# Two block-diagonal gate tiles fed by stacked 16-row copies, and an attention transpose moved ahead of a projection

**Profiler page.** How to read it: one execution, slowest core, us unless ns; L and a number is a source line. 1 busy time by engine, 2 the same in 40 slices (tenths; PEclk the granted TensorE clock), 3 DMA queues, 4 the chain that set the end, 5 groups by cost and what they waited for, 6 DMA issues and landing times.

```text
span 1625.5 us, 24268 instructions
## 1 busy us (share of the span) xinstructions
PE 1605.9 (99%) x7380; PEld 1327.6 (82%) x7380; DVE 903.0 (56%) x1159; ACT 572.3 (35%) x1078; POOL 1236.0 (76%) x1330
## 2 busy tenths in 40 slices
PE   8999999999999999999999999999999999999997
PEld 6888888888888888888888888888888888788887
DVE  6566536642264666666622479677865558405502
ACT  4687435442235886254422244200001003102100
POOL 4787866777776788777777768688887778877775
PEclk8999999999999999999999999999999999999999
DMA  4445432233344454522333584344422222733632
GB/s 150 133 120 128 127 90 85 75 100 97 94 148 125 121 132 114 158 83 74 88 100 94 149 273 122 100 116 119 119 73 72 71 65 67 244 94 111 218 111 88
DMA packets 121462, 188.86 MB, mean 116 GB/s; under 512 B 13668, under 2 KB 45796, under 8 KB 121380
## 3 DMA queue, kind: packets, MB, share of 16 engines
q1 hardware_dynamic: 97476, 144.03, 32.0%
q10 hardware_dynamic: 23904, 43.79, 8.3%
HBM read 162.73 MB, written 17.56 MB: 111 GB/s over the span
## 4 chain that ended last, share of the span: by engine, by line
PE 92%; DVE 4%; issue 2%; ACT 2%; POOL 0%; DMA 0%; DVEq 0%; POOLq 0%; ACTq 0%
PE ps L872 15%; PE ps L871 15%; PE ps L870 14%; PE ps L1121 8%; PE ps L1123 8%; PE ps L1122 8%; PE ps L1219 4%; PE ps L1220 4%; PE ps L1221 4%; PE ps L943 1%; PE ps L945 1%; PE ps L944 1%; PE ps L1032 1%; DVE rows_r L2297 1%; PE ps L1294 1%
## 5 line engine op out<-in xcount | busy, mean ns | idle before, releaser
L688 POOL TENSOR_TENSOR w_lo<-w_raw,w_hi 128x512 fp32r<-128x512 f32 (+2 forms) x374 | 448.9, 1200 | 31.2
L685 POOL TENSOR_SCALAR w_hi<-w_raw 128x512 fp32r<-128x512 f32 (+2 forms) x374 | 241.5, 646 | 199.0 <-PE ps L872 129.1
L872 PE MATMUL ps<-h_hi,w_lo 128*128 128x512 f32 x672 | 264.5, 394 | 0.0
L871 PE MATMUL ps<-h_lo,w_hi 128*128 128x512 f32 x672 | 263.1, 392 | 0.0
L870 PE MATMUL ps<-h_hi,w_hi 128*128 128x512 f32 x672 | 262.1, 390 | 0.6 <-DVE g_h L1936 0.5
L870 PEld LDWEIGHTS ps<-h_hi,w_hi 128*128 128x128 f32 x672 | 126.3, 188 | 28.3 <-DVE g_h L1936 1.5
L871 PEld LDWEIGHTS ps<-h_lo,w_hi 128*128 128x128 f32 x672 | 126.2, 188 | 28.1
L872 PEld LDWEIGHTS ps<-h_hi,w_lo 128*128 128x128 f32 x672 | 126.4, 188 | 26.0
L1121 PE MATMUL ps<-t,w_hi 128*128 128x512 f32 x352 | 138.7, 394 | 0.6 <-POOL w_lo L763 0.5
L1123 PE MATMUL ps<-t,w_lo 128*128 128x512 f32 x352 | 137.9, 392 | 0.0
L1122 PE MATMUL ps<-t,w_hi 128*128 128x512 f32 x352 | 136.9, 389 | 0.0
(11 more groups left out here) (389 smaller groups left out, 4109.5 us busy)
## 6 DMA issues: line engine op xcount, KB each, us to landing
w_raw<-w_f SPq DMA_DIRECT2D x68, 256.0 KB, 3.2
w_raw<-w_step SPq DMA_DIRECT2D x64, 256.0 KB, 2.8
w_raw<-w_b SPq DMA_DIRECT2D x64, 256.0 KB, 3.1
w_raw<-w_d SPq DMA_DIRECT2D x64, 256.0 KB, 2.7
w_raw<-w_a SPq DMA_DIRECT2D x96, 128.0 KB, 2.1
w_raw<-w_q SPq DMA_DIRECT2D x32, 256.0 KB, 3.2
w_raw<-w_o SPq DMA_DIRECT2D x32, 256.0 KB, 3.1
mix_hl<-uc_hl ACTq DMA_DIRECT2D x24, 256.0 KB, 4.6
```

What stands on the lines that cost most here:

```text
L685: nc.gpsimd.tensor_scalar(w_hi[:, s, w], w_raw[:, s, w], 1.0, 0.0, ALU.mult, ALU.add).then_inc(w_hi_made, 1)
L688: nc.gpsimd.tensor_tensor(w_lo[:, s, w], w_raw[:, s, w], rd(w_hi[:, s, w]), ALU.subtract).then_inc(w_lo_made, 1)
L871: mm(out, w_hi[:, s, w], x_lo, start=False, stop=False)
L872: last = mm(out, w_lo[:, s, w], x_hi, start=False, stop=(k == total - 1))
```

**Old kernel.**

- time, median of 3 (lowest to highest): 1627.27 us (1626.41 to 1629.12)
- the profiled execution: time / span: 1627.33 us / 1625.5 us
- granted TensorE clock, mean: 0.995
- TensorE matmuls: busy, share, count: 1605.9 us, 99%, 7380
- VectorE: 903.0 us, 56%
- ScalarE: 572.3 us, 35%
- GpSimd: 1236.0 us, 76%
- chain that ended last, by engine: PE 92%, DVE 4%, issue 2%, ACT 2%

**Task.**

```python
def rg_lru_branch(u, conv_w, conv_b, w_rg, b_rg, w_ig, b_ig, lru_lambda):
    # u: causal depthwise convolution of width 4, D_RNN = 1280 channels
    ub = u.reshape(B, S, N_LRU_BLOCKS, LRU_BLOCK)          # 16 blocks of 80
    r = sigmoid(einsum("bsnc,ncd->bsnd", ub, w_rg).reshape(B, S, D_RNN) + b_rg)
    i = sigmoid(einsum("bsnc,ncd->bsnd", ub, w_ig).reshape(B, S, D_RNN) + b_ig)
    log_a = -LRU_C * r * softplus(-lru_lambda)
    a = exp(log_a)
    b = sqrt(-expm1(2.0 * log_a)) * (i * u)
    _, h = associative_scan(_lru_combine, (a, b), axis=1)
    return h
...
h = rms_norm(x, norm_pre_mix)
# one projection gives lru_u, lru_y, q, k, v and two merge gates
lru_out = rg_lru_branch(lru_u, ...) * gelu(lru_y)
attn_out = sliding_window_sink_attention(q, k, v, attn_sinks)   # softmax over 128 keys
merged = g_lru * (lru_out @ w_lru_br) + g_attn * (attn_out @ w_attn_br)
x = x + rms_norm(merged @ w_out, norm_post_mix)
x = x + rms_norm(swiglu(rms_norm(x, norm_pre_ffn)), norm_post_ffn)
```

**Patch.** Gate tiles 2 and 7 leave `MIXED`. For them 16 rows of either neighbour are copied four times (high, low, high, low), eight copies a tile in place of two, all into the high-part buffer. The weights of these 16 rows are loaded four times over, by one broadcast DMA for each neighbour; GpSimd puts the low part of the split over the high part in partitions 32 to 63 and 96 to 127, so that one matmul of 128 rows stands where three stood. Besides, in both halves the turn of chunk 0's probabilities comes directly behind chunk 1's scores and ahead of the projection.

```diff
--- before.py
+++ after.py
@@ -70,7 +70,7 @@
 
 
 
-MIXED = (1, 2, 3, 6, 7, 8)
+MIXED = (1, 3, 6, 8)
 
 
 NEAR = {4: (3, P - 32), 5: (6, 0), 9: (8, P - 32)}
@@ -78,9 +78,13 @@
 STACKED = 96
 
 
+BOTH = (2, 7)
+BOTH_ROWS = 16
+
+
 def mix_count(h, j):
     same = range(j % 3, KR, 3)
-    dmas = [2 if i in MIXED else len(STACK) if i in NEAR else 0 for i in same]
+    dmas = [2 if i in MIXED else len(STACK) if i in NEAR else 8 if i in BOTH else 0 for i in same]
     return 16 * (h * sum(dmas) + sum(dmas[:j // 3 + 1]))
 
 GATED = {"step": 0, "tail": 8}
@@ -534,6 +538,15 @@
                                          dram[g, P // 2:P, off:off + P]).then_inc(mix_loaded[s], 16)
                         sp_eng.dma_start(w_raw[:, s, 0:P], dram[g, :, off + P:off + 2 * P])\
                             .then_inc(w_loaded[s], 16)
+                    elif i in BOTH:
+                        for half, r, near in ((slice(0, P // 2), 0, off + 2 * P),
+                                              (slice(P // 2, P), P - BOTH_ROWS, off)):
+                            sp_eng.dma_start(w_raw[half, s, P:2 * P],
+                                             dram[g, r:r + BOTH_ROWS, near:near + P]
+                                             .rearrange("(o r) c -> o r c", o=1)
+                                             .broadcast_to([4, BOTH_ROWS, P])).then_inc(mix_loaded[s], 16)
+                        sp_eng.dma_start(w_raw[:, s, 0:P], dram[g, :, off + P:off + 2 * P])\
+                            .then_inc(w_loaded[s], 16)
                     elif i not in NEAR:
                         sp_eng.dma_start(w_raw[:, s, 0:2 * P], dram[g, :, off:off + 2 * P])\
                             .then_inc(w_loaded[s], 16)
@@ -693,7 +706,14 @@
             def split_gate_lo(n, s, i):
 
                 pool.wait_ge(w_hi_made, n + 1)
-                if i not in NEAR:
+                if i in BOTH:
+                    near, w = slice(P, 2 * P), slice(0, P)
+                    for r in (slice(32, 64), slice(96, P)):
+                        nc.gpsimd.tensor_tensor(w_hi[r, s, near], w_raw[r, s, near],
+                                                rd(w_hi[r, s, near]), ALU.subtract).then_inc(w_stacked, 1)
+                        stacked.append(n)
+                    pool.wait_ge(w_stacked, len(stacked))
+                elif i not in NEAR:
                     w = slice(0, 2 * P)
                 else:
                     r, near, w = slice(64, STACKED), slice(P, 2 * P), slice(0, P)
@@ -710,7 +730,7 @@
                     s, w = b % RING, slice(0, (4 if size == 4 else 2) * P)
                     pool.wait_ge(w_loaded[s], (n // RING + b // RING + 1) * 16)
                     if size < 4 and i:
-                        used[s] += 2 if i in MIXED else 1
+                        used[s] += 2 if i in MIXED or i in BOTH else 1
                         pool.wait_ge(mix_loaded[s], 16 * used[s])
                     pool.wait_ge(blocks_done, n + b - RING + 1)
                     if size == 4 or i not in NEAR:
@@ -917,7 +937,9 @@
                     mm(out, w_hi[:, s, own], own_hi, start=True, stop=False)
                     mm(out, w_hi[:, s, own], own_lo, start=False, stop=False)
                     mm(out, w_lo[:, s, own], own_hi, start=False, stop=False)
-                    if j not in NEAR:
+                    if j in BOTH:
+                        last = mm(out, w_hi[:, s, near], mix_hi[:, j % 3, :], start=False, stop=True)
+                    elif j not in NEAR:
                         near_hi, near_lo = ((mix_hi[:, j % 3, :], mix_lo[:, j % 3, :]) if j else
                                             (uc_hi[:, 1, :], uc_lo[:, 1, :]))
                         mm(out, w_hi[:, s, near], near_hi, start=False, stop=False)
@@ -1068,8 +1090,8 @@
 
                             pe.wait_ge(r_made, KR * (h + 1))
                             pe.wait_ge(i_made, KR * (h + 1))
-                            project(0, n, 0, A_STEP[:4], h_hi, h_lo, inner=lambda: turn_probs(h, 0),
-                                    inner_at=1)
+                            turn_probs(h, 0)
+                            project(0, n, 0, A_STEP[:4], h_hi, h_lo)
                             pe.wait_ge(v_hi_made, 4 * (h + 1))
                             pe.wait_ge(v_lo_made, 4 * (h + 1))
                         else:
@@ -1375,6 +1397,12 @@
                     if to in MIXED:
                         act.dma_start(rd(mix_hl[r, :, to % 3, :]), rd(uc_hl[r, :, j % 4, :]))\
                             .then_inc(mix_made[to % 3], 16)
+                    elif to in BOTH:
+                        r = slice(0, BOTH_ROWS) if to < j else slice(P - BOTH_ROWS, P)
+                        for c in range(4):
+                            row = (0 if to < j else P // 2) + BOTH_ROWS * c
+                            act.dma_start(rd(mix_hi[row:row + BOTH_ROWS, to % 3, :]),
+                                          rd(uc_hl[r, c % 2, j % 4, :])).then_inc(mix_made[to % 3], 16)
                     elif to in NEAR and NEAR[to][0] == j:
                         r = slice(NEAR[to][1], NEAR[to][1] + 32)
                         for row, part in STACK:
```

**Predicted.** TensorE, busy 99% of the span, was taken to bound the kernel. 1627.3 - 3.7 (matmuls) + 9.2 (waits) - 3.0 (turn) = 1629.8, taken as 1629.2 us; range 1623.5 to 1633.

**Effect.** The edit hardly moved the run time (+0.20%).

| | kernel before | kernel after |
|---|---|---|
| time, median of 42 runs each | 1627.13 us | 1630.58 us |
| ratio after / before, 95% interval | | 1.0020 (1.0012 to 1.0027) |
| the profiled execution: time / span | 1627.33 / 1625.5 us | 1630.38 / 1628.6 us |
| TensorE matmuls | 7380 | 7364 |
| granted clock, mean | 0.995 | 0.995 |

The change makes the kernel 0.2% slower: 3.3 us by the ratio, 2.0 to 4.4 us by its interval. Two executions of the kernel after were disturbed and are left out of the ratio (1906.11 us, at a granted clock of 0.784, and 3257.93 us). TensorE's 16 matmuls are gone, and the span is 3.1 us longer all the same.

What follows compares the result with a forecast made beforehand.

Steps and rivals of the forecast that it cites:

- 16 matmuls fewer: Gates of tiles 2 and 7, both halves: two matmuls fewer in each of two gates, 0.23 us each, 3.7 us saved.
- Three more issues behind each of tiles 1, 3, 6 and 8: ScalarE's queue: about 0.65 us per issue; decay, table load, gelu and next convolution start some 1.6 to 1.9 us later.
- TensorE waits 9.2 us for that: Gates behind tiles 1, 3, 6 and 8: the next tile's delayed copy makes TensorE wait 4.6 us a half.
- GpSimd's 16 extra subtractions: Low parts of the split weights on GpSimd: small subtractions of about 0.45 us each, expected to fall into its slack.
- The strongest way to clearly slower: Gates 2 and 7: fourth small copies land only 4.5 us after issue, waits about 1 us each, time 1633 us.
- the earlier turn costs no wait: First attention: probabilities ready at 238.47, before second scores end near 239.6; freed 2.75 us earlier, removing both VectorE waits, 3.0 us.
- copies that might land sooner: Sum of 1629.8 lowered to 1629.2 us, the waits being an upper reading; later copies still in time would give 1622.

**Why the prediction was nearly right, and which step missed.**

The main cause of the outcome: ScalarE's queue takes about 0.61 us to issue one of the new copies of 32 KB (0.67 for one of 256 KB), and the change adds 24 issues. Behind tiles 3, 6 and 8, and in the second half behind tile 1 as well, they no longer fit into the time in which ScalarE waited for VectorE, so the copy behind the next convolution is issued later, lands later, and TensorE waits for it at its tile's gates. Each of the seven gates that waited started 0.09 us after its last copy landed. The kernel went from 1627.13 to 1630.58 us (ratio 1.0020, 1.0012 to 1.0027). With nothing but these issues added to the kernel before (two 64-row copies of tiles 2 and 7 made in four each) it took 1634.07 us against 1627.52. With the whole change and the new copies issued by SyncE's queue it took 1622.69. The forecast gave 0.49 to a change within 0.2% and 0.33 to slower than that; the measured ratio lies on the border of the two.

- 16 matmuls fewer, at 0.23 us each, give 3.7 us. Right: the counts are 7380 and 7364. In the kernel after, the distances from the gates of tiles 2 and 7 to the next gates hold waits in both halves; with the copies issued by SyncE three of the four fell by 0.9 to 1.0 us (13.73 to 12.82 twice, 13.82 to 12.82), and the gate stages gained 3.0 us.
- Three more issues behind each of tiles 1, 3, 6 and 8 start ScalarE's following work 1.6 to 1.9 us later. Right: seen from TensorE's next gates, the decay behind the copies came 1.7 us later in the iterations of tiles 3 and 6 of the first half. Four issues of the new copies took 2.53 us, and the decay behind them, which had waited 1.6 us for VectorE, now came straight after the last issue with 3.35 us of idle put down to the issues.
- TensorE waits 9.2 us for that: in each half 0.3 behind tile 1, 1.5 behind tile 3, 1.5 behind tile 6, 1.3 behind tile 8. Right in sum: the stages of gates (from the first gate matmul of tile 0 to that of tile 9's second gate) grew from 117.47 and 117.77 us to 119.56 and 121.42, 5.7 us net of 3.7 gained, so TensorE stood 9.4. By place, from the distances between the gates of successive tiles: 0.0 and 1.1, 1.1 and 1.6, 1.6 and 1.9, 1.3 and 0.9 us, first and second half. So the halves are 3.9 and 5.5 us and not 4.6 each, and that they add up so closely is partly luck. In the second half 1.2 of the 1.9 us are at tile 5, whose copies are issued ahead of the new ones behind tile 6: that lateness was carried over from the iterations before, which the forecast did not have. The Trainium skill, Perfetto Trace Analysis, What "DMA-bound" means, names the issuing engine's sequencer as one of the things that a kernel can be bound by, its slices being descriptor generation and not the movement of data; this trace agrees, with copies of an eighth of the size (32 for 256 KB) issued in 0.61 for 0.67 us.
- GpSimd's 16 extra subtractions fall into its slack. Right: they took 0.46 us each in the median, and with GpSimd's work as in the change and only the issues moved, 0.2 us of wait for split weights was left in these stages.
- The strongest way to clearly slower: the fourth small copies land 4.5 us after issue, and gates 2 and 7 wait about 1 us each themselves. It did not come about: copies of 32 KB landed in 1.9 to 3.1 us (median 2.1), and of these gates only tile 2's in the second half came late for them, by 0.2 us. With copies of 64 KB in the same number tile 2's waited 0.64 us in the first half.
- **The step that missed: the earlier turn costs no wait, and both waits of the turn go, 3.0 us.** It was read from the first half alone, where the probabilities are ready 1.1 us before the scores end. In the second half of the kernel before (start us, duration us) they are ready at 702.22 (701.00 + 1.22), and the scores end near 701.4, as TensorE's next matmul starts at 701.35:

```profile
701.00 1.22 DVE L2042 TENSOR_TENSOR prob<-prob,stat 128x1024 f32<-128x1024 f32 x1
701.35 0.40 PE L870 MATMUL ps<-h_hi,w_hi 128*128 128x512 f32 x1
...
716.98 1.09 PE L1032 MATMUL ps<-eye,prob 128*128 128x128 f32 x8 [1.19 <-DVE prob L2042]
```

So the wait of 1.19 us at the second chunk's turn went and one of about 1.0 us came at the first chunk's. By the trace with the turn moved alone, the move gains 2.0 us in the first half and next to nothing in the second, 1.8 us in all. That kernel took 1625.10 us against 1627.52, a ratio of 0.9981 (0.9972 to 0.9990).

The sum with the measured terms is 1627.3 - 3.7 + 9.4 - 1.8 = 1631.2, against 1630.6 measured (in the traced execution TensorE came to its full clock 1.7 us earlier than in the one before, which alone gave 0.9 us) and 1629.2 forecast. The forecast had also taken 0.6 us off its own sum of 1629.8, for copies that might land sooner. The small ones did. But six of the seven waits at gates were for large copies for tiles 1, 3, 6 and 8, which the change does not touch, and these took 3.4 to 5.2 us to land, against 3.7 to 5.4 for the same six before; the seventh was for one of tile 5's copies of 64 KB, which took 3.8.

**What to carry to other kernels.**

A DMA can cost the engine that issues it about the same time whatever its size (here 0.61 us for 32 KB and 0.67 for 256 KB); on a compute engine count these issues as instructions of its chain and look where they can hide, which is only in an idle that ends later than they do. When copies are split or added, the first to suffer is the next item that the same queue serves, which may have no part in the change. Before a transfer's issue is moved for a gain, read the place in every repetition of the stage: the two halves of this kernel differ by 2 us in whether a result is ready.

The Trainium skill, Trainium Kernel Development and Optimization, Key Constraints, says that DMAs issued from several engines' queues share the same 16 DMA engines and that spreading them only saves the sequencer's issue time. Here this saving was the whole matter: the same copies from the other queue made the kernel 7.9 us faster (1630.6 to 1622.7 us by the medians, from two series).

**What the runs showed of the hardware that was not expected.**

- A copy from on-chip memory to on-chip memory of 16 rows and 32 KB took 0.58 to 0.62 us to issue and 1.9 to 3.1 us to land, one of 256 KB 0.63 to 0.72 and 3.2 to 5.2 us, both on ScalarE's queue in the kernel after. On SyncE's queue, between weight loads of up to 256 KB, the small ones took 1.9 to 3.1 us as well (median 2.0), so no queueing behind the loads shows.
- Making each of eight 256 KB copies in four of 64 KB at the same place cost more (6.5 us over the kernel) than the whole change with its shorter matmul work (3.3 us). The Trainium skill, Perfetto Trace Analysis, DMA Optimizations, says that splitting DMAs may let a task complete sooner if the DMA engines are generally idle. They were busy at a mean share of 0.44 to 0.49 in these stages, and the split made the following tiles' copies later: each piece landed sooner after its own issue (2.3 to 4.1 us), but the issuing queue was held longer.
